# A mixture-of-experts stage: the first two products from fp32 to three f32r passes, weights streamed as 1 MB pieces, expert loop unrolled

## The chip, the cores and the metric

The kernel runs on one core of one Trainium2 chip. The time is device time of that core in microseconds (us), from one launch. Runs of the kernel before gave 3224.14, 3227.23 and 3227.51 us; their median, 3227.23 us, is what the change is measured against.

## What is computed

A decoder of two layers over 1024 tokens of width 1024, all fp32. Each layer has a token mixer, a mixture of experts and a gated embedding. The change touches the mixture of experts alone. There, each token goes to 2 of 32 experts; the 2048 assignments are sorted by expert and padded to blocks of 128 rows:

```python
buf_x = x_pad[buf_tok].reshape(n_blocks, MOE_BLOCK, D)      # D = 1024, MOE_BLOCK = 128
...
def expert_block(args):
    xb, e = args
    return (jax.nn.silu(xb @ w1[e]) * (xb @ w3[e])) @ w2[e]  # w1, w3: 1024 x 512; w2: 512 x 1024
...
buf_y = lax.map(expert_block, (buf_x, block_expert)).reshape(R, D)
y = buf_y[dest] * g_sorted[:, None].astype(buf_y.dtype)
```

Each expert has three matrices of 2 MB (2,097,152 bytes) each, 6 MB in all, and there are 32 experts in each of the two layers.

## The kernel before

A layer's stage of experts (`stage_experts`, line 1145 on) has 32 blocks, one for each expert with up to 128 rows of its own, and after them "further" blocks for experts that got more than 128 rows, as many as the router's result says. Layer 0 runs 2 further blocks on this data, layer 1 none (the line of their transposes, L1449, has 16 instructions in all, 8 a block).

A block goes through these steps. GpSimd gathers up to 128 rows of x from DRAM by an indirect DMA (`gather`, L1206). TensorE transposes them (`turn_x`, L1226, 8 transposes), ScalarE and VectorE copy half of the result each to SBUF (L1264, L1269). TensorE multiplies with w1 and w3 (`products13`, L1236): 16 products of 128x128 by 128x512 in fp32, each of which is two TensorE instructions in the trace, so 32. ScalarE takes the silu of the first sum (L1274), VectorE multiplies with the second (`gate`, L1280). TensorE transposes the result (`turn_g`, L1243, 4 transposes), ScalarE copies it as a rounded high part `gT_hi` in fp32r (L1285) and VectorE subtracts to get the rest, `gT_lo` (L1289). ScalarE and VectorE split w2 in the same way into `w2_hi` and `w2_lo` (L1298, L1303; four pieces of 128x1024). TensorE then multiplies by w2 (`products2`) in 8 products, each in three fp32r passes, 24 instructions:

```python
def three_passes(nc, out, x, w, first, last):
    nc.tensor.matmul(out, x[0], w[0], start=first, stop=False)         # L353 hi * hi
    nc.tensor.matmul(out, x[0], w[1], start=False, stop=False)         # L354 hi * lo
    return nc.tensor.matmul(out, x[1], w[0], start=False, stop=last)   # L355 lo * hi
```

ScalarE and VectorE copy half of the sum each to SBUF (L1308, L1313) and GpSimd scatters the rows to DRAM (`scatter`, L1217).

The order is fixed by hand. TensorE, in its step for block b, runs products13(b), turn_x(b+1), products2(b-1), turn_g(b). ScalarE and VectorE have their own fixed order, and every engine runs its list in order. Every hand-over is a semaphore. SyncE issues the loads: a whole matrix (2 MB) at a time, into two buffers for each of w1, w3 and w2 (96 KB of a partition), when TensorE or the split has done with the buffer's last user. The loads of the first two experts, 12 MB, are issued at the start of the stage before (`load_first`, from `stage_route`). Blocks 4 and up (3 and up on the compute engines) run in hardware loops of two blocks a turn. A further block has its own code, which runs one step after the other in buffer 0.

Of the kernel before, what the change touches and what calls it, by code (L numbers as in the profile page):

```python
# [1117 lines left out]

class ExpertWeights:


    def __init__(self, core, name, w1, w3, w2):
        self.ctx = ctx = ExitStack()
        nc = core.nc
        self.buffers, self.loaded, self.source = {}, {}, {}
        for n, w, slots, width in (("w1", w1, KD, FE), ("w3", w3, KD, FE), ("w2", w2, KF, D)):
            self.buffers[n] = ctx.enter_context(nc.sbuf_tensor(f"{name}_{n}", [P, 2, slots, width], F32))
            self.loaded[n] = [nc.alloc_semaphore(f"{name}_{n}_in{u}") for u in range(2)]
            self.source[n] = w.rearrange("e (p k) f -> e p k f", p=P)

        def clear():
            nc.clear_and_free_semaphores([x for pair in self.loaded.values() for x in pair])
            nc.all_engine_barrier(sem_only=True)

        ctx.callback(clear)

    def load(self, sp, n, e, u):
        sp.dma_start(self.buffers[n][:, u], self.source[n][ds(e, 1)].squeeze(0)).then_inc(self.loaded[n][u], 16)

    def load_first(self, sp):  # L1140

        for e in range(2):
            for n in ("w1", "w3", "w2"):
                self.load(sp, n, e, e)


def stage_experts(core, name, xn_d, y_d, weights, slots, more):
# [6 lines left out]
    ctx, sb, ps, sem = stage_tools(core, name)  # L1154
    with ctx:
        w1_b, w3_b, w2_b = (weights.buffers[n] for n in ("w1", "w3", "w2"))
        token = sb("token", [P, NBC], I32)
        x_at = [sb(f"x_at{i}", [P, 1], I32) for i in range(2)]
        y_at = [sb(f"y_at{i}", [P, 1], I32) for i in range(2)]
        xg = sb("xg", [P, 2, D])  # L1160
        xgT = sb("xgT", [P, 2, KD, P])
        si = sb("si", [P, 2, FE])
        gg = sb("gg", [P, 2, FE])
        gT_hi, gT_lo = (sb(n, [P, 2, KF, P], F32R) for n in ("gT_hi", "gT_lo"))
        w2_hi, w2_lo = (sb(n, [P, KF, D], F32R) for n in ("w2_hi", "w2_lo"))
        yo = sb("yo", [P, 2, D])
        px = ps("px", [P, 2, BANK])
        ph = ps("ph", [P, 2, BANK])
        pt = ps("pt", [P, BANK])
        py = ps("py", [P, 2, BANK])  # L1170


# [4 lines left out]
        def body_semaphores(kind):  # L1177
            names = ("x_at_set", "y_at_set", "x_turned", "xT_act", "xT_dve", "h1_sum", "h3_sum",
                     "silu_ready", "g_ready", "g_turned", "gT_hi", "gT_ready", "w2_hi", "w2_split", "y_sum", "y_act", "y_dve", "yo_free")

            of_buffers = ("x_in", "y_out")
            loads = {f"{n}_in": weights.loaded[n] if kind == "first" else [sem(f"{kind}_{n}_in")] for n in ("w1", "w3", "w2")}
            return loads | {n: sem(f"{kind}_{n}") for n in names} | {n: [sem(f"{kind}_{n}{u}") for u in range(2 if kind == "first" else 1)] for n in of_buffers}

        first, further = body_semaphores("first"), body_semaphores("further")

        def wait(eng, s, value):

            if not isinstance(value, int) or value > 0:
                eng.wait_ge(s, value)  # L1190

        def pairs(eng, step, start, end):

            with eng.Fori(0, (end - start) // 2) as i:
                for n in range(start, start + 2):
                    step(i * 2 + n, n % 2, i + n // 2)

        def gather(pool, column, b, u, v, s):  # L1200
            wait(pool, s["x_turned"], b * 2 - 2)
            pool.wait_ge(tables, 1)
            nc.gpsimd.tensor_copy(x_at[u][:], token[:, ds(column, 1)]).then_inc(s["x_at_set"], 1)
            pool.wait_ge(s["x_at_set"], b + 1)
            pool.sem_inc(passed, 1)
            pool.indirect_dma_start(xg[:, u], None, xn_d, bass.IndirectOffsetOnAxis(ap=x_at[u][:], axis=0),  # L1206
                                    bounds_check=bound["x"], oob_is_err=False).then_inc(s["x_in"][u], 16)

        def scatter(pool, column, b, u, v, s):
            wait(pool, s["y_out"][u], v * 16)  # L1210
            pool.wait_ge(tables, 1)
            nc.gpsimd.tensor_copy(y_at[u][:], slots[:, ds(column, 1)]).then_inc(s["y_at_set"], 1)
            pool.wait_ge(s["y_at_set"], b + 1)
            pool.wait_ge(s["y_act"], b + 1)
            pool.wait_ge(s["y_dve"], b + 1)
            pool.sem_inc(passed, 1)
            pool.indirect_dma_start(y_d, bass.IndirectOffsetOnAxis(ap=y_at[u][:], axis=0), yo[:, u], None,  # L1217
                                    bounds_check=bound["y"], oob_is_err=False).then_inc(s["y_out"][u], 16)

        def turn_x(pe, b, u, v, s):  # L1220
            pe.wait_ge(s["x_in"][u], v * 16 + 16)
            wait(pe, s["xT_act"], b)
            wait(pe, s["xT_dve"], b)
            for half in range(2):
                for c in range(4):
                    last = nc.tensor.transpose(px[:, half, c * P:(c + 1) * P], xg[:, u, 4 * half + c::KD], core.ident[:])  # L1226
                last.then_inc(s["x_turned"], 1)

        def products13(pe, b, u, v, s):
            pe.wait_ge(s["xT_act"], b + 1)  # L1230
            pe.wait_ge(s["xT_dve"], b + 1)
            wait(pe, s["g_ready"], b)
            for i, w in enumerate((w1_b, w3_b)):
                pe.wait_ge(s[("w1_in", "w3_in")[i]][u], v * 16 + 16)
                for k in range(KD):
                    last = nc.tensor.matmul(ph[:, i], xgT[:, u, k], w[:, u, k], start=k == 0, stop=k == KD - 1)  # L1236
                last.then_inc(s[("h1_sum", "h3_sum")[i]], 1)

        def turn_g(pe, b, u, v, s):
            pe.wait_ge(s["g_ready"], b + 1)  # L1240
            wait(pe, s["gT_ready"], b)
            for c in range(KF):
                last = nc.tensor.transpose(pt[:, c * P:(c + 1) * P], gg[:, u, c::KF], core.ident[:])  # L1243
            last.then_inc(s["g_turned"], 1)

        def multiply2(pe, b, u, s):
            for half in range(2):
                cols = slice(half * BANK, (half + 1) * BANK)
                for k in range(KF):
                    if half == 0:  # L1250
                        pe.wait_ge(s["w2_split"], b * KF + k + 1)
                    last = three_passes(nc, py[:, half], (gT_hi[:, u, k], gT_lo[:, u, k]), (w2_hi[:, k, cols], w2_lo[:, k, cols]), k == 0, k == KF - 1)
            return last

        def products2(pe, b, u, v, s):
            pe.wait_ge(s["gT_ready"], b + 1)
            wait(pe, s["y_act"], b)
            wait(pe, s["y_dve"], b)
            multiply2(pe, b, u, s).then_inc(s["y_sum"], 1)

        def keep_x_act(act, b, u, v, s):
            act.wait_ge(s["x_turned"], b * 2 + 1)
            wait(act, s["h3_sum"], b - 1)
            nc.scalar.copy(xgT[:, u, 0:4], px[:, 0].rearrange("p (k n) -> p k n", n=P)).then_inc(s["xT_act"], 1)  # L1264

        def keep_x_dve(dve, b, u, v, s):
            dve.wait_ge(s["x_turned"], b * 2 + 2)
            wait(dve, s["h3_sum"], b - 1)
            nc.vector.tensor_copy(xgT[:, u, 4:8], px[:, 1].rearrange("p (k n) -> p k n", n=P)).then_inc(s["xT_dve"], 1)  # L1269

        def silu(act, b, u, v, s):
            act.wait_ge(s["h1_sum"], b + 1)
            wait(act, s["g_ready"], b - 1)
            nc.scalar.activation(si[:, u], ph[:, 0], ACT.Silu).then_inc(s["silu_ready"], 1)  # L1274

        def gate(dve, b, u, v, s):
            dve.wait_ge(s["silu_ready"], b + 1)
            dve.wait_ge(s["h3_sum"], b + 1)
            wait(dve, s["g_turned"], b - 1)
            nc.vector.tensor_tensor(gg[:, u], ph[:, 1], si[:, u], ALU.mult).then_inc(s["g_ready"], 1)  # L1280

        def keep_g_hi(act, b, u, v, s):
            act.wait_ge(s["g_turned"], b + 1)
            wait(act, s["y_sum"], b - 1)
            nc.scalar.copy(gT_hi[:, u], pt[:].rearrange("p (k n) -> p k n", n=P)).then_inc(s["gT_hi"], 1)  # L1285
# [10 lines left out]
        def split_w2_hi(u, s):  # L1296
            for k in range(KF):
                nc.scalar.copy(w2_hi[:, k], w2_b[:, u, k]).then_inc(s["w2_hi"], 1)  # L1298
# [976 lines left out]
```

## Time and profile before

| what | value |
|---|---|
| median of 3 runs | 3227.23 us (3224.14 to 3227.51) |
| span of the profiled execution, first to last instruction | 3225.5 us |
| TensorE's granted clock, mean over the span | 0.941 of full |
| TensorE matmul busy | 2885.4 us, 89% |
| TensorE weight load busy | 1872.9 us, 58% |
| VectorE busy | 1327.1 us, 41% |
| ScalarE busy | 977.9 us, 30% |
| GpSimd busy | 277.4 us, 9% |
| DMA queue of SyncE | 539.86 MB, 43.8% of the 16 engines' span |

The profile comes from one execution; its span lies 1.7 us under the median of the runs. Spans of matmuls overlap, because TensorE begins one while the one before still drains, so the mean length of a matmul is longer than the distance between two. The DMA share is the mean busy share of the core's 16 DMA engines. The stages of experts lie at about 705 to 1442 us (layer 0) and 2346 to 3025 us (layer 1).

### The profile page before, as it was taken

What the parts mean: (1) busy time and instruction counts of PE and PEld (TensorE: products, weight loads), DVE (VectorE), ACT (ScalarE), POOL (GpSimd) and SP (SyncE); (2) the same over time, 40 slices, a digit from 0 to 9 for tenths busy, and PEclk for the clock granted to TensorE, in tenths of its full rate; (3) what the DMA queues carried; (4) which work ended last, traced back from release to release, by engine and by line L of the source; (5) the groups of instructions that cost most, each with busy time, mean ns of one, the idle gap of its engine ahead of it and who ended that gap; (6) DMA issues with size and microseconds to landing.
All of it is one profiled execution on the core that took longest, in us unless ns stands there. A gap on an engine that the chain in (4) does not pass through costs nothing. (4 is left out here: it accounts for less than half of the span.)

```text
span 3225.5 us, 31252 instructions
## 1 busy us (share of the span) xinstructions
PE 2885.4 (89%) x10770; PEld 1872.9 (58%) x10770; DVE 1327.1 (41%) x2557; ACT 977.9 (30%) x1631; POOL 277.4 (9%) x304
## 2 busy tenths in 40 slices
PE   6999899959999999964989995999689999999478
PEld 5888777745555555543745443557545555555356
DVE  3112144353333333326245887753533333333353
ACT  4222111112222222214134554552222222222333
POOL 0000000001111111102000001000011111111200
PEclk8999999979999999986999997999889999999789
DMA  3222252158888888725011000001468888888321
GB/s 135 101 101 102 72 194 79 41 234 332 329 330 334 331 333 324 286 85 189 1 37 53 27 1 9 1 1 52 190 254 335 324 325 328 333 335 335 122 82 53
DMA packets 107571, 574.74 MB, mean 178 GB/s; under 512 B 25424, under 2 KB 37584, under 8 KB 79696
## 3 DMA queue, kind: packets, MB, share of 16 engines
q1 hardware_dynamic: 88176, 539.86, 43.8%
q0 software_dynamic: 19296, 33.60, 3.0%
q8 instruction: 58, 0.95, 0.1%
q14 instruction: 41, 0.34, 0.0%
HBM read 546.12 MB, written 63.96 MB: 189 GB/s over the span
## 5 line engine op out<-in xcount | busy, mean ns | idle before, releaser
L1236 PE MATMUL exp_ph<-experts_w,exp_xgT 128*128 128x512 f32 x2048 | 893.1, 594 | 1.9 <-issue 1.7
L1236 PEld LDWEIGHTS exp_ph<-experts_w,exp_xgT 128*128 128x128 f32 x2048 | 386.4, 191 | 463.8 <-issue 463.8
L1303 DVE TENSOR_TENSOR exp_w_lo<-experts_w,exp_w_hi 128x1024 fp32r<-128x1024 f32 x264 | 306.2, 1220 | 18.8 <-ACT exp_w_hi L1298 18.8
L1298 ACT CAST exp_w_hi<-experts_w 128x1024 fp32r<-128x1024 f32 x264 | 257.1, 1054 | 1.7 <-DMA experts_w<-in_moe_w 1.7
L1280 DVE TENSOR_TENSOR exp_gg<-exp_ph,exp_si 128x512 f32<-128x512 f32 x64 | 44.3, 692 | 502.2 <-issue 454.6
L1656 PE MATMUL proj_pp<-at_in_chunks,at_xT 128*128 128x512 f32 (+1 forms) x640 | 239.8, 528 | 1.6 <-PEq L105 1.6
L353 PE MATMUL exp_py<-exp_w_hi,exp_gT_hi 128*128 128x512 f32 x528 | 216.0, 409 | 9.1 <-DVE exp_w_lo L1303 6.0
L355 PE MATMUL exp_py<-exp_w_hi,exp_gT_lo 128*128 128x512 f32 x528 | 209.0, 396 | 0.0
L354 PE MATMUL exp_py<-exp_w_lo,exp_gT_hi 128*128 128x512 f32 x528 | 208.2, 394 | 0.0
L353 PE MATMUL gin_pu<-gin_hi,mix_hi 128*128 128x512 f32 x512 | 200.1, 391 | 3.6 <-DVE gin_lo L432 3.6
L354 PE MATMUL gin_pu<-gin_lo,mix_hi 128*128 128x512 f32 x512 | 200.0, 391 | 0.0
L355 PE MATMUL gin_pu<-gin_hi,mix_lo 128*128 128x512 f32 x512 | 199.9, 390 | 0.0
L1264 ACT COPY exp_xgT<-exp_px 128x512 f32<-128x512 f32 x64 | 37.5, 586 | 477.5 <-PE exp_px L1226 477.5
L1656 PEld LDWEIGHTS proj_pp<-at_in_chunks,at_xT 128*128 128x128 f32 x640 | 109.8, 191 | 109.7 <-issue 109.7
L1313 DVE COPY exp_yo<-exp_py 128x512 f32<-128x512 f32 x64 | 44.3, 692 | 306.8 <-PE exp_py L355 306.8
L1217 POOL DMA_INDIRECT pair_rows<-exp_yo,exp_y_at x64 | 65.0, 1016 | 1090.7 <-DVE exp_yo L1313 1090.7
L1308 ACT COPY exp_yo<-exp_py 128x512 f32<-128x512 f32 x64 | 37.5, 586 | 354.8 <-PE exp_py L355 354.8
L344 PE MATMUL pn_turned<-ident,pn_xn 128*128 128x128 f32 x128 | 31.5, 426 | 105.9 <-DVE pn_xn L297 105.9
L353 PEld LDWEIGHTS exp_py<-exp_w_hi,exp_gT_hi 128*128 128x128 f32 x528 | 100.7, 191 | 30.8 <-issue 10.1
L432 DVE TENSOR_TENSOR gin_lo<-gm_in_chunks,gin_hi 128x512 fp32r<-128x512 f32 x64 | 43.5, 690 | 179.3 <-ACT gin_hi L413 179.3
L355 PEld LDWEIGHTS exp_py<-exp_w_hi,exp_gT_lo 128*128 128x128 f32 x528 | 100.5, 190 | 22.7
L353 PE MATMUL pe_pg<-pe_wg_hi,ple_hi 128*128 128x512 f32 x256 | 110.6, 432 | 3.0 <-DVE pe_wg_lo L836 3.0
(324 smaller groups left out, 4372.0 us busy)
## 6 DMA issues: line engine op xcount, KB each, us to landing
experts_w<-in_moe_w SPq DMA_DIRECT2D x198, 2048.0 KB, 8.1
gm_in_chunks<-in_a_w_in SPq DMA_DIRECT2D x8, 2048.0 KB, 8.7
gmlp_rows<-gin_act_out SPq DMA_DIRECT2D x64, 256.0 KB, 2.0
pn_y<-pair_rows SPq DMA_DIRECT2D x16, 1024.0 KB, 6.0
gout_v<-gmlp_rows SPq DMA_DIRECT2D x16, 512.0 KB, 5.0
gout_u<-gmlp_rows SPq DMA_DIRECT2D x16, 512.0 KB, 3.9
gout_raw<-in_a_w_out SPq DMA_DIRECT2D x16, 512.0 KB, 8.7
xn_rows<-ffn_xn SPq DMA_DIRECT2D x16, 512.0 KB, 2.6
```

Of the source, the lines that this page charges most:

```text
L353: nc.tensor.matmul(out, x[0], w[0], start=first, stop=False)
L354: nc.tensor.matmul(out, x[0], w[1], start=False, stop=False)
L355: return nc.tensor.matmul(out, x[1], w[0], start=False, stop=last)
L432: nc.vector.tensor_tensor(lo[:, c % 2, k], raw[:, c % 2, k], hi[:, c % 2, k].bitcast(F32), ALU.subtract).then_inc(lo_ready, 1)
L1217: pool.indirect_dma_start(y_d, bass.IndirectOffsetOnAxis(ap=y_at[u][:], axis=0), yo[:, u], None, bounds_check=bound["y"], oob_is_err=False ...
L1236: last = nc.tensor.matmul(ph[:, i], xgT[:, u, k], w[:, u, k], start=k == 0, stop=k == KD - 1)
L1264: nc.scalar.copy(xgT[:, u, 0:4], px[:, 0].rearrange("p (k n) -> p k n", n=P)).then_inc(s["xT_act"], 1)
L1280: nc.vector.tensor_tensor(gg[:, u], ph[:, 1], si[:, u], ALU.mult).then_inc(s["g_ready"], 1)
L1298: nc.scalar.copy(w2_hi[:, k], w2_b[:, u, k]).then_inc(s["w2_hi"], 1)
L1303: nc.vector.tensor_tensor(w2_lo[:, k], w2_b[:, u, k], w2_hi[:, k].bitcast(F32), ALU.subtract).then_inc(s["w2_split"], 1)
L1313: nc.vector.tensor_copy(yo[:, u, BANK:D], py[:, 1]).then_inc(s["y_dve"], 1)
L1656: last = nc.tensor.matmul(pp[:, j % 2, 0:width(j)], xT[:, k, t * P:(t + 1) * P], w_b[:, i % 2, k, 0:width(j)], start=k == 0, stop=k == KD - 1)
```

## The change

The products with w1 and w3 are done as three fp32r passes, as those with w2 already were. So x, too, is split into `xT_hi` (ScalarE) and `xT_lo` (VectorE), and all of w1, w3 and w2 go through the split. All weights come in as 1 MB pieces (128 partitions of 8 KB, half a matrix each) in one ring of 7 raw buffers; each piece is split as one instruction on ScalarE and one on VectorE (128x2048 elements) into a ring of 5 pairs `w_hi`, `w_lo`. `USES` lists the pieces in the order in which TensorE uses them. The 32 blocks are written out, with no loop. ScalarE alone copies the sum y (128x1024 at once) and x's high part. GpSimd takes its indices straight from the table, without a copy to a small buffer first. Before the stage, 7 pieces (7 MB) are loaded ahead where it was 12 MB.

```diff
+PIECES = 6
+PIECE = 2048
+RAW = 7
+SPLIT = 5
+USES = [(b - (q > 3), q) for b in range(NE + 1) for q in range(PIECES) if (0 if q < 4 else 1) <= b < NE + (q > 3)]
...
+    def load(self, sp, s):
+        sp.dma_start(self.raw[:, s % RAW], self.piece(*USES[s])).then_inc(self.loaded[s % RAW], 16)
...
     def load_first(self, sp):
...
+        for s in range(RAW):
+            self.load(sp, s)
...
+            for k in range(4):
+                kk = q % 2 * 4 + k
+                last = three_passes(nc, ph[:, q // 2], (xT_hi[:, kk], xT_lo[:, kk]), (columns(w_hi, slot, q, k), columns(w_lo, slot, q, k)), kk == 0, kk == KD - 1)
...
+        def copy_w_hi(source, slot):
+            return nc.scalar.copy(w_hi[:, slot], raw[:, source])
+
+        def take_w_lo(source, slot):
+            return nc.vector.tensor_tensor(w_lo[:, slot], raw[:, source], w_hi[:, slot].bitcast(F32), ALU.subtract)
...
             def _(sp):
...
+                for s in range(RAW, NS):
+                    sp.wait_ge(first["w_lo"], s - RAW + 1)
+                    weights.load(sp, s)
...
             def _(pool):
...
+                for b in range(2, NE):
+                    gather(b)
+                    scatter(b - 2)
...
             def _(pe):
...
+                def use(b, q):
+                    s = place(b, q)
+                    pe.wait_ge(first["w_lo"], s + 1)
+                    (products13 if q < 4 else products2)(q, s % SPLIT).then_inc(first["w_used"], 1)
+
+                turn(0)
+                for b in range(NE + 1):
+                    if b < NE:
+                        pe.wait_ge(first["xT_lo"], b + 1)
+                        if b:
+                            pe.wait_ge(first["silu_ready"], b)
+                        use(b, 0)
+                        use(b, 1)
+                        if b:
+                            pe.wait_ge(first["g_ready"], b)
+                        use(b, 2)
+                        use(b, 3)
+                    if b < NE - 1:
+                        turn(b + 1)
+                    if b:
+                        pe.wait_ge(first["gT_lo"], b)
+                        if b > 1:
+                            pe.wait_ge(first["y_ready"], b - 1)
+                        use(b - 1, 4)
+                        use(b - 1, 5)
+                    if b < NE:
+                        pe.wait_ge(first["g_ready"], b + 1)
+                        turn_g().then_inc(first["g_turned"], 1)
...
             def _(act):
...
+                    act.wait_ge(weights.loaded[s % RAW], 16 * (s // RAW + 1))
+                    if s >= SPLIT:
+                        act.wait_ge(first["w_used"], s - SPLIT + 1)
+                    copy_w_hi(s % RAW, s % SPLIT).then_inc(first["w_hi"], 1)
...
+                for s in range(4):
+                    split(s)
+                keep_x(0)
+                for b in range(NE):
+                    s = place(b, 0)
+                    split(s + 4)
+                    split(s + 5)
+                    act.wait_ge(first["w_used"], place(b, 1) + 1)
+                    if b:
+                        act.wait_ge(first["g_ready"], b)
+                    nc.scalar.activation(si[:], ph[:, 0], ACT.Silu).then_inc(first["silu_ready"], 1)
+                    split(s + 6)
+                    split(s + 7)
+                    if b:
+                        split(s + 8)
+                    if b < NE - 1:
+                        keep_x(b + 1)
+                    if b:
+                        split(s + 9)
+                        keep_y(b - 1)
+                    act.wait_ge(first["g_turned"], b + 1)
+                    copy_g_hi().then_inc(first["gT_hi"], 1)
+                keep_y(NE - 1)
...
+                for s in range(4):
+                    split(s)
+                keep_x(0)
+                for b in range(NE):
+                    s = place(b, 0)
+                    for n in range(4, 8):
+                        split(s + n)
+                    dve.wait_ge(first["silu_ready"], b + 1)
+                    dve.wait_ge(first["w_used"], place(b, 3) + 1)
+                    nc.vector.tensor_tensor(gg[:], ph[:, 1], si[:], ALU.mult).then_inc(first["g_ready"], 1)
+                    if b:
+                        split(s + 8)
+                    if b < NE - 1:
+                        keep_x(b + 1)
+                    if b:
+                        split(s + 9)
+                    dve.wait_ge(first["gT_hi"], b + 1)
+                    take_g_lo().then_inc(first["gT_lo"], 1)
```

In a further block, ScalarE and VectorE split pieces 0 and 1, then take x's parts, then split 2 and 3, then silu and gate, with pieces 4 and 5 split on VectorE after the gate and before `gT_lo`. Piece 0 of a further block waits until all pieces of the block before have been used.

## Rows read from the trace of the kernel before

**Rows 1.** Instruction groups, 740:1340 us (29 blocks): line, op, count | busy us, mean ns | idle
```profile
L1236 PE MATMUL exp_ph<-experts_w,exp_xgT 128*128 128x512 f32 x937 | 407.1, 592 | 0.0
L1303 DVE TENSOR_TENSOR exp_w_lo<-experts_w,exp_w_hi 128x1024 fp32r<-128x1024 f32 x116 | 134.6, 1220 | 7.3 <-ACT exp_w_hi L1298 7.3
L1298 ACT CAST exp_w_hi<-experts_w 128x1024 fp32r<-128x1024 f32 x116 | 113.0, 1053 | 0.0
L353 PE MATMUL exp_py<-exp_w_hi,exp_gT_hi 128*128 128x512 f32 x232 | 93.4, 403 | 0.0
...
L1206 POOL DMA_INDIRECT exp_xg<-xn_rows,exp_x_at x29 | 35.5, 1223 | 22.9 <-POOL exp_x_at L1203 22.9
...
L1280 DVE TENSOR_TENSOR exp_gg<-exp_ph,exp_si 128x512 f32<-128x512 f32 x29 | 20.1, 692 | 220.1 <-issue 212.1 <-PE exp_ph L1236 8.0
...
L1285 ACT CAST exp_gT_hi<-exp_pt 128x512 fp32r<-128x512 f32 x29 | 17.2, 592 | 0.0
```

**Rows 2.** Waits of SyncE's queue, 740:1340 us: total, times, longest us
```profile
SPq L1138 <- PE exp_ph L1236: 532.6, 57, 12.7
```

**Rows 3.** Timeline of TensorE, one block and the first of the next: start us, length
```profile
1019.40 13.90 PE L1236 MATMUL exp_ph<-experts_w,exp_xgT 128*128 128x512 f32 x32
1033.13 1.04 PE L1226 MATMUL exp_px<-ident,exp_xg 128*128 128x128 f32 x8
1033.93 0.48 PE L353 MATMUL exp_py<-exp_w_hi,exp_gT_hi 128*128 128x512 f32 x1
1034.24 0.40 PE L354 MATMUL exp_py<-exp_w_lo,exp_gT_hi 128*128 128x512 f32 x1
...
1039.51 0.63 PE L1243 MATMUL exp_pt<-ident,exp_gg 128*128 128x128 f32 x4
1039.98 1.02 PE L1236 MATMUL exp_ph<-experts_w,exp_xgT 128*128 128x512 f32 x2
```

**Rows 4.** Windows: busy us (count) of each engine, clock, DMA share, GB/s
```profile
731.21:1348.68 617.47, 617.47 (x2041) 358.57 (x2041) 221.78 (x240) 180.91 (x240) 91.51 (x116) 1.00 0.86 331
...
150.00:200.00 50.00, 50.00 (x222) 41.44 (x221) 6.23 (x9) 9.86 (x18) 0.00 (x0) 1.00 0.24 90
...
690.00:700.00 10.00, 0.00 (x0) 0.00 (x0) 9.42 (x20) 0.00 (x0) 0.00 (x0) 0.50 1.01 433
...
1456.00:1468.00 12.00, 0.00 (x0) 0.00 (x0) 3.66 (x5) 7.01 (x10) 8.05 (x3) 0.50 1.01 408
```

**Rows 5.** DMA issues, 740:1340 us and 1360:1440 us (second row): median us to landing
```profile
exp_xg<-xn_rows,exp_x_at POOLq DMA_INDIRECT x29, 4.4
...
exp_xg<-xn_rows,exp_x_at POOLq DMA_INDIRECT x2, 2.8
```

**Rows 6.** Timeline of TensorE and VectorE, start of layer 0's experts
```profile
704.68 0.19 DVE L1493 TENSOR_SCALAR exp_token<-slots 128x48 int32<-128x48 int32 x1 [1.32 <-PEq L890]
...
711.31 1.98 PE L1226 MATMUL exp_px<-ident,exp_xg 128*128 128x128 f32 x8 [9.16 <-DMA exp_xg<-xn_rows,exp_x_at]
714.11 15.37 PE L1236 MATMUL exp_ph<-experts_w,exp_xgT 128*128 128x512 f32 x32 [0.83 <-issue]
...
731.21 13.97 PE L1236 MATMUL exp_ph<-experts_w,exp_xgT 128*128 128x512 f32 x32
```

**Rows 7.** Timeline of TensorE: block 31, then the first further block
```profile
1348.68 13.90 PE L1236 MATMUL exp_ph<-experts_w,exp_xgT 128*128 128x512 f32 x32
...
1371.51 0.47 PE L353 MATMUL exp_py<-exp_w_hi,exp_gT_hi 128*128 128x512 f32 x1 [2.98 <-DVE exp_w_lo L1303]
...
1381.61 1.22 PE L1449 MATMUL exp_px<-ident,exp_xg 128*128 128x128 f32 x8 [2.50 <-issue]
1383.65 16.81 PE L1437 MATMUL exp_ph<-experts_w,exp_xgT 128*128 128x512 f32 x32 [0.83 <-ACT exp_xgT L1476]
```

**Rows 8.** DMA queues of the instructions, 100:330 us: packets, MB, share of 16 engines
```profile
q8 instruction: 8, 0.13, 0.2%
q14 instruction: 2, 0.02, 0.0%
```

More of the change, by code:

```diff
@@ L1177, in body_semaphores @@
         def body_semaphores(kind):
[L1178 to L1183, printed above, removed]
@@ L1185, in stage_experts @@
-        first, further = body_semaphores("first"), body_semaphores("further")
[L1187 to L1223, printed above, removed]
-            for half in range(2):
[L1225 to L1237, printed above, removed]
@@ L1271, in silu @@
[L1271 to L1285, printed above, removed]
@@ new lines, in body_semaphores, with columns @@
+            return {n: sem(f"{kind}_{n}") for n in names}
+        first, further = body_semaphores("first"), body_semaphores("further")
+        x_in, y_out = ([sem(f"{n}{u}") for u in range(2)] for n in ("x_in", "y_out"))
+        more_in = [sem(f"more_in{q}") for q in range(PIECES)]
+        more_x_in, more_y_out = sem("more_x_in"), sem("more_y_out")
+        def columns(x, slot, q, k, half=0):
+            width = FE if q < 4 else D
+            first_column = k * width + half * BANK
+            return x[:, slot, first_column:first_column + BANK]
@@ new lines, in turn_x, with products13, products2 @@
+        def turn_x(u):
+            for k in range(KD):
+                last = nc.tensor.transpose(px[:, k * P:(k + 1) * P], xg[:, u, k::KD], core.ident[:])
+            return last
+        def products13(q, slot):
+            for k in range(4):
+                kk = q % 2 * 4 + k
+                last = three_passes(nc, ph[:, q // 2], (xT_hi[:, kk], xT_lo[:, kk]), (columns(w_hi, slot, q, k), columns(w_lo, slot, q, k)), kk == 0, kk == KD - 1)
+            return last
+        def products2(q, slot):
+            for half in range(2):
+                for k in range(2):
+                    kk = q % 2 * 2 + k
+                    last = three_passes(nc, py[:, half * BANK:(half + 1) * BANK], (gT_hi[:, kk], gT_lo[:, kk]), (columns(w_hi, slot, q, k, half), columns(w_lo, slot, q, k, half)), kk == 0, kk == KF - 1)
+            return last
@@ L1352, in _ @@
                     e = sp.value_load(more[0:1, 0:1], min_val=0, max_val=NE - 1)
-                    for n, done, each in served:
-                        more_load(e, n, first[done], (NE - 1) * each)
+                    for q in range(PIECES):
+                        sp.wait_ge(first["w_lo"], max(s for s in range(NS) if s % RAW == q) + 1)
+                        more_load(e, q)
                 with sp.Fori(1, N_MORE) as j:
@@ L1357, in _ @@
                         e = sp.value_load(more[0:1, ds(j, 1)], min_val=0, max_val=NE - 1)
-                        for n, done, each in served:
-                            more_load(e, n, further[done], j * each)
+                        for q in range(PIECES):
+                            sp.wait_ge(further["w_lo"], j * PIECES + (q - PIECES + 1))
+                            more_load(e, q)
             @block.gpsimd
@@ L1385, in _ @@
+                pool.wait_ge(first["x_turned"], NE - 1)
                 more_gather(0)
                 for b in (NE - 2, NE - 1):
-                    scatter(pool, b, b, b % 2, b // 2, first)
-                for done in first["y_out"]:
+                    scatter(b)
+                for done in y_out:
                     pool.wait_ge(done, 16 * NE // 2)
@@ L1446, in turn_x_now, with turn @@
-                def turn_x_now(pe):
-                    for half in range(2):
-                        for c in range(4):
-                            last = nc.tensor.transpose(px[:, half, c * P:(c + 1) * P], xg[:, 0, 4 * half + c::KD], core.ident[:])
-                        last.then_inc(further["x_turned"], 1)
+                def turn(b):
+                    pe.wait_ge(x_in[b % 2], 16 * (b // 2 + 1))
+                    if b:
+                        pe.wait_ge(first["xT_lo"], b)
+                    turn_x(b % 2).then_inc(first["x_turned"], 1)
@@ new lines, in _ @@
+                pe.wait_ge(first["y_ready"], NE)
+                pe.sem_inc(further["w_used"], PIECES)
+                def more_step(j):
+                    pe.wait_ge(more_x_in, j * 16 + 16)
+                    turn_x(0).then_inc(further["x_turned"], 1)
+                    pe.wait_ge(further["xT_lo"], j + 1)
+                    for q in range(4):
+                        pe.wait_ge(further["w_lo"], j * PIECES + q + 1)
+                        products13(q, q).then_inc(further["w_used"], 1)
+                    pe.wait_ge(further["g_ready"], j + 1)
+                    turn_g().then_inc(further["g_turned"], 1)
+                    pe.wait_ge(further["gT_lo"], j + 1)
+                    for q in range(4, PIECES):
+                        pe.wait_ge(further["w_lo"], j * PIECES + q + 1)
+                        products2(q, q % SPLIT).then_inc(further["w_used"], 1)
```

291 lines of the change are left out of this document (106 added, 185 removed).

## The prediction

> **What bounds the kernel now.** I read the instruction groups of the experts' steady state first. In 600 us TensorE's products with w1 and w3 took 407.1 us and had no idle time before them; nor had the w2 passes [rows 1]. The windows view shows TensorE busy in all of 617.47 us at full clock, VectorE in 36% and ScalarE in 29% of them [rows 4]. The wait table of SyncE's queue settles whether the loads are the bound: SyncE stood 532.6 us waiting for TensorE to free a buffer [rows 2], so the DMA waits for TensorE and not the reverse. The timeline gives the length of a block: block 1 begins at 731.21 and block 31 at 1348.68 [rows 6, 7], so 30 blocks at 20.58 us. Within one block [rows 3]: 32 fp32 instructions, 1033.13 - 1019.40 = 13.73 us (0.429 each); 8 transposes 0.80; 24 f32r passes, 1039.51 - 1033.93 = 5.58; 4 transposes 0.47.
>
> **The change, part by part.** *Passes instead of fp32.* One fp32 product costs 2 x 0.429 = 0.858 us. A pass must be counted by the distance between two, not by its mean length of 0.403 [rows 1], in which two overlap. The stage of long three-pass streams runs 222 in 50 us, 0.225 each [rows 4]; the first after transposes takes 0.31 [rows 3]. Three passes are 0.68, so a product saves 0.18. A block then needs 72 x 0.225 = 16.2, twice 0.08 for a first pass, 0.80 and 0.47 for the transposes: 17.7 us. That saves 2.9 a block if nothing else is late.
>
> *The splits.* All six pieces of a block now pass ScalarE and VectorE. On VectorE 512 columns take 0.692 and 1024 take 1.220 [rows 1]; the added 0.53 for 512 more gives 2.28 for 2048. On ScalarE 0.592 and 1.053 give 1.98, and 1.05 for x or y. VectorE's sum for a block is 6 x 2.28 + 1.22 (x low part) + 2 x 0.69 (gate, g low part) = 16.3 us; ScalarE's 6 x 1.98 + 2 x 1.05 + 2 x 0.6 = 15.2. Both are under 17.7, VectorE by only 8%, and each runs its list in order, so I followed one block, t = 0 at its first product. Pieces are used until 2.8, 5.5, 8.2 and 10.95, the transposes of x end at 11.75, the w2 pieces at 14.5 and 17.2, turn_g at 17.7. ScalarE's silu waits for the second piece (5.7), and behind it stand the splits of two pieces, done at 8.2 and 10.3; VectorE follows them to 10.5 and 12.8, makes the gate until 13.5, splits s+8 until 15.8 and then takes x's low part of the next block until 17.0. TensorE needs that at 17.7. Slack 0.7 us, the tightest hand-over of the loop. The gate (13.5, needed at 17.2) and the weights (each piece ready over 5 us before its use) have room. At VectorE's dearer end, 2 x 1.220 = 2.44 for a split, the chain still ends at 17.5.
>
> *The loads.* A block moves 331 GB/s x 20.58 us = 6.81 MB [rows 4]; at 17.7 us this asks for 385 GB/s. With 16 KB a partition and nothing else running but VectorE, the engines gave 433 at a share of 1.01; with 8 KB a partition, as the new pieces have, beside other loads, 408 [rows 4]. So a block's transfers take 15.7 to 16.7 us. A dearer bound comes from the steady state itself: share 0.86 of 20.58 us is 17.7 us of packet time per block [rows 4], exactly the new block; with the factor 433/408 for the smaller pieces it would be 18.8. I take 16.7, the row of the same piece size, and keep 18.8 for the range. The ring gives a piece some 15 us from its issue (VectorE has split the piece 7 earlier) to its split; smaller pieces and an extra issue each are hidden by that.
>
> The Trainium skill (DMA: Bandwidth & Descriptors, "Specifications") gives a core about 358 GB/s from HBM, against a fabric ceiling of 435. This speaks against the change; here the trace disagrees with it, with 433 over 10 us and 408 over 12 us [rows 4], both read from DRAM. By the page the block would take 6.81 / 358 = 19.0 us, and the sum would come out some 80 us longer, an estimate.
>
> *The gather.* It follows the scatter directly, without index copies. y is ready 0.8 us into the next block; scatter and gather issue in about 1.2 each and rows land 4.4 us after an issue under load [rows 1, 5]: 6.4, needed at 10.95. No cost.
>
> *Start.* Before, the first product began at 714.11 and block 1 at 731.21 [rows 6]. Now VectorE splits four pieces before x: from about 704.7, when VectorE's first instruction of the stage ran [rows 6], the first high part is ready at 706.7, four low parts end at 715.7, x's at 716.9, and TensorE begins at 717.0, 2.9 late. The first three passes run at half clock, as the first block did (15.37 against 13.90 [rows 6, 7]). In block 0 the gate stands behind the splits of pieces 4 to 7, of which two wait for TensorE's first two pieces: about 731.8 instead of 729.5, and x of block 1 is ready at 733.0. So block 1 begins 1.9 us later than before. The 7 MB ahead need 17 us at 433 GB/s, well inside the stage before, which held 12 MB.
>
> *End.* After block 31 the last w2 products waited 2.98 for the split, and began at 1371.51 at half clock; TensorE's last ended at 1381.61 - 2.50 = 1379.1 [rows 7]: 30.4 us from block 31's start, 31.1 with the y copy. Now the splits are done before and only gT's two copies stand in between, 1.5 us: 10.95 + 5.5 + 0.5 + 1.5 + 5.6 + 1.25 for the whole y copy on ScalarE = 25.3, with half a us for the clock 25.8. Saved 5.3.
>
> *Further blocks*, two in layer 0, none in layer 1. There the splits are not hidden. Before, products began 2.04 us after the transposes [rows 7]; now two splits on both engines and x's two parts come first, 7.9 us: 5.9 lost. After the gate, VectorE splits pieces 4 and 5 (4.5 us) ahead of gT_lo, of which the transposes and ScalarE's copy hide 1.5: 3.0 lost. Whole y copy 0.4 lost, products 2.8 saved. That is 6.5 a block; with the clock falling in the longer pauses (16.81 against 13.90 us for the same 32 instructions after one [rows 7]) about 8.5, 17 for both.
>
> *Sum.* A layer: 30 x 2.88 = 86.4, less 1.9 at the start, plus 5.3 at the end: 90. Two layers less 17: 163 us. The profiled execution's span is 3225.5; 3225.5 - 163 = 3062.5, and the runs' median lies 1.7 above the span: **3064 us**.
>
> **The rivals.** *A: the loads become the bound.* For it: 385 GB/s is 94% of 408, and by packet time there is no reserve at all. Against it: with SyncE waiting for buffers nearly all the time the engines never had to show what they can do, and twice they showed over 400. A block of 18.8 us costs 1.1 x 62 = 68: 3132; something between, 18.2, gives 3095. The page's 358 GB/s belongs to this case. The further blocks and start stay as worked out. Chance 0.29, as the share and the peaks disagree.
>
> *B: the chain through ScalarE and VectorE binds*: hand-overs longer than I took, or an instruction of 2048 columns dearer than its two halves. Each 0.1 us past the slack of 0.7 costs 6.2 us. Five hand-overs at 0.25 more each (+1.25) and dear splits (+0.5) give a block of 18.8, again 3130; the middle is 3095. Against it: VectorE's instructions are steady (1.22 mean) and the slack takes in the dear split. Chance 0.13.
>
> *C: slower than before, by instruction fetch.* 32 blocks written out must be fetched while the DMA engines are full, where a loop was there already. In the long unrolled three-pass stage 10 packets came in 230 us [rows 8], with 222 passes in 50 us [rows 4]: one packet for about 102 matmuls. A new block has 84: 53 packets in both layers. If TensorE waits for each as long as a transfer on another queue takes under load, 4.4 us [rows 5], that is 233 us and the kernel ends at 3297. It decides from 163 / 53 = 3.1 us a packet. Against it: that unrolled stage was busy 50.00 of 50.00 us [rows 4], though its DMA share was 0.24 only. Chance 0.04. The Trainium skill (Runtime: NRT & Kernel Launch, "Instruction fetch mechanics") says that the sequencer fetches the next page while it executes the current one, which would leave C at no cost; no run so far shows it under a full DMA.
>
> **How the numbers follow.** TensorE stays the bound with a block of 17.5 to 18.0 us: chance 0.53, its own range 3045 to 3085. A 0.29, B 0.13, C 0.04, and 0.01 for no change. The range 3045 to 3130 leaves out C, the upper ends of A and B and a block under 17.4. A time within 0.2% (6 us) is about what a measurement of this kernel cannot tell from no change. Faster 0.94, same 0.01, slower 0.05.
>
> **What would show it.** In the profile after: block starts 17.7 us apart with TensorE's clock at 1.00 and no idle time ahead of L353; a wait of the first pass of a block for x's low part speaks for B; ScalarE waiting for the weights' DMA at a share near 1.0 for A; TensorE idle with no releaser at odd places for C. VectorE should be near 92%, DMA near 385 GB/s. I am wrong above all if the sustained DMA rate in the stage is under 385.

## The result, and the profile after

| kernel | median of 4 runs, us | lowest to highest |
|---|---|---|
| before | 3227.37 | 3224.14 to 3227.96 |
| after | 3144.07 | 3139.00 to 3149.60 |

The ratio is 0.9745 (0.9731 to 0.9759): faster by 2.5%. The forecast was 3064 us, range 3045 to 3130: the sign was right, the size was not. The spans fell by 3225.5 - 3143.0 = 82.5 us, where 163 were expected.

First the steady state. The windows view of the kernel after has the columns of [rows 4].

```profile
900.00:1000.00 100.00, 95.70 (x446) 78.60 (x444) 85.24 (x49) 75.86 (x54) 10.88 (x10) 1.00 0.97 366
1000.00:1100.00 100.00, 93.55 (x431) 78.41 (x432) 81.07 (x46) 72.47 (x51) 10.86 (x10) 0.97 0.89 340
1100.00:1200.00 100.00, 95.92 (x451) 79.51 (x450) 85.94 (x50) 76.20 (x55) 10.87 (x10) 1.00 0.97 374
1200.00:1300.00 100.00, 99.06 (x465) 82.56 (x464) 89.29 (x51) 80.40 (x57) 13.04 (x12) 1.00 0.97 364
```

TensorE is no longer busy all the time, as it was in [rows 4]: 93.6 to 99.1 of 100 us. The DMA share is 0.97 in most rows. A reader who stops here will say that the loads have become the bound. The waits say something else (kernel after, 800 to 1200 us: total, times, longest us; the first row is of SyncE's queue).

```profile
SPq L1152 <- DVE exp_w_lo L1244: 354.5, 125, 8.9
...
PEld exp_px L1205 <- DMA exp_xg<-xn_rows,exp_token: 27.0, 12, 4.2
PE exp_px L1205 <- DMA exp_xg<-xn_rows,exp_token: 21.9, 12, 3.8
```

Nobody waits for the DMA of the weights. (SyncE still waits most of the time for a free buffer, as in [rows 2]; the fourth experiment shows that this by itself says nothing on the loads.) TensorE waits for one thing: the gathered rows of x. It does so in 12 of some 22 blocks. The timeline of TensorE shows a late block and, behind it, an undisturbed one.

```profile
1003.41 1.97 PE L1205 MATMUL exp_px<-ident,exp_xg 128*128 128x128 f32 x8 [3.64 <-DMA exp_xg<-xn_rows,exp_token]
1005.04 0.77 PE L353 MATMUL exp_py<-exp_w_hi,exp_gT_hi 128*128 128x512 f32 x1
...
1006.47 0.46 PE L353 MATMUL exp_py<-exp_w_hi,exp_gT_hi 128*128 128x512 f32 x1
...
1011.74 0.48 PE L353 MATMUL exp_ph<-exp_w_hi,exp_xT_hi 128*128 128x512 f32 x1
...
1022.74 1.05 PE L1205 MATMUL exp_px<-ident,exp_xg 128*128 128x128 f32 x8
1023.55 0.47 PE L353 MATMUL exp_py<-exp_w_hi,exp_gT_hi 128*128 128x512 f32 x1
...
1024.33 0.39 PE L353 MATMUL exp_py<-exp_w_hi,exp_gT_hi 128*128 128x512 f32 x1
...
1029.12 0.63 PE L1225 MATMUL exp_pt<-ident,exp_gg 128*128 128x128 f32 x4
1029.51 0.48 PE L353 MATMUL exp_ph<-exp_w_hi,exp_xT_hi 128*128 128x512 f32 x1
```

The undisturbed block takes 1029.51 - 1011.74 = 17.77 us (20.58 before). The late one loses 3.64 us in the wait. After the pause TensorE works at a granted clock of 0.50 (the 1.2 GHz level) for the next 3 us: from the transposes to the fourth pass it takes 1006.47 - 1003.41 = 3.06 us, against 1024.33 - 1022.74 = 1.59 in the undisturbed block. Now GpSimd's timeline at the start of that undisturbed block.

```profile
1012.84 1.15 POOL L1290 DMA_INDIRECT pair_rows<-exp_yo,slots  x1 [20.64 <-ACT exp_yo L1409]
1014.30 1.02 POOL L1285 DMA_INDIRECT exp_xg<-xn_rows,exp_token  x1 [0.30 <-issue]
```

GpSimd waits for y, issues the scatter, and then the gather for the next block, 1014.30 - 1011.74 = 2.56 us into the block. TensorE wants the rows at 1022.74, so they have 8.44 us. The DMA issues of 760 to 1300 us answer to [rows 5] (count, KB each where one size, median us to landing):

```profile
experts_raw<-in_moe_w SPq DMA_DIRECT2D x171, 1024.0 KB, 7.3
pair_rows<-exp_yo,slots POOLq DMA_INDIRECT x28, 8.3
exp_xg<-xn_rows,exp_token POOLq DMA_INDIRECT x28, 8.4
```

A gather now takes 8.4 us, not 4.4. Its median is the room it has; over the whole kernel it ranges from 3.4 to 12.4 us, against 2.3 to 6.3 before. So about every second block is late. From the first scatter of layer 0 to its 30th are 551.43 us, and 29 blocks of 17.77 make 515.3: 36.1 us lost. In layer 1 it is 34.2. Of these 70.3 us, 26.3 and 21.1 are TensorE's 27 waits for the rows. The rest follows them: nine of these waits have a stretch at a clock of 0.50 behind them, as the one above, and the others lose a few tenths of a us beyond their length.

The start of layer 0's experts answers to [rows 6] (timeline of all engines).

```profile
706.45 8.90 DVE L1244 TENSOR_TENSOR exp_w_lo<-experts_raw,exp_w_hi 128x2048 fp32r<-128x2048 f32 x4 [1.71 <-ACT exp_w_hi L1241]
706.80 3.02 POOL L1285 DMA_INDIRECT exp_xg<-xn_rows,exp_token  x1 [0.29 <-POOL exp_xg L1294]
...
715.40 1.97 PE L1205 MATMUL exp_px<-ident,exp_xg 128*128 128x128 f32 x8 [13.39 <-DMA exp_xg<-xn_rows,exp_token]
...
718.45 1.23 DVE L1232 TENSOR_TENSOR exp_xT_lo<-exp_px,exp_xT_hi 128x1024 fp32r<-128x1024 f32 x1 [3.11 <-ACT exp_xT_hi L1229]
719.73 0.79 PE L353 MATMUL exp_ph<-exp_w_hi,exp_xT_hi 128*128 128x512 f32 x1 [2.36 <-DVE exp_xT_lo L1232]
```

VectorE's four splits end at 715.35, as forecast (715.7). But the rows of x came only then: the gather took GpSimd 3.02 us instead of 1.2, and the transposes began at 715.40 instead of 711.31 [rows 6]. So x's own low part came after them, and the first product began at 719.73, not at 717.0. Block 1 began at 736.42 (forecast 733.1), with another 0.38 us of idle time ahead of it and a mean clock of 0.69 in its first 5.6 us. The first scatter is some 5 us later than the forecast's times put it.

The further blocks of layer 0 answer to the second half of [rows 7] (TensorE's timeline).

```profile
1342.62 0.79 PE L353 MATMUL exp_ph<-exp_w_hi,exp_xT_hi 128*128 128x512 f32 x1 [5.08 <-DVE exp_xT_lo L1232]
...
1362.12 0.79 PE L353 MATMUL exp_py<-exp_w_hi,exp_gT_hi 128*128 128x512 f32 x1 [4.33 <-DVE exp_gT_lo L1238]
...
1377.84 0.79 PE L353 MATMUL exp_ph<-exp_w_hi,exp_xT_hi 128*128 128x512 f32 x1 [7.75 <-DVE exp_xT_lo L1232]
```

From the last regular scatter to the last further one are 72.2 us (1334.86 to 1407.09), 57.6 before: 14.6 lost, where 17 were forecast. Together: 70.3 for late gathers, about 10 for the two starts, 4 for a block of 17.77 instead of 17.7, less 2.4 for the further blocks, make some 82, against 80 us between forecast and result.

### The profile page after: what moved, and what is told of

The parts are those of the page before. It is cut to its first block and busy times, and to the rows that moved or that the text cites. A ratio compares the mean times of both kernels' runs of the same rounds, so it can differ in the third digit from the quotient of the medians.

```text
span 3143.0 us, 31625 instructions
## 1 busy us (share of the span) xinstructions
PE 2725.7 (87%) x11824; PEld 2081.5 (66%) x11826; DVE 1892.5 (60%) x2623; ACT 1520.2 (48%) x1763; POOL 227.6 (7%) x176
## 5 line engine op out<-in xcount | busy, mean ns | idle before, releaser
L1244 DVE TENSOR_TENSOR exp_w_lo<-experts_raw,exp_w_hi 128x2048 fp32r<-128x2048 f32 x396 | 900.2, 2289 | 210.7 <-ACT exp_w_hi L1241 208.2
L1241 ACT CAST exp_w_hi<-experts_raw 128x2048 fp32r<-128x2048 f32 x396 | 754.0, 1911 | 216.1 <-PE exp_py L355 86.2
L353 PE MATMUL exp_ph<-exp_w_hi,exp_xT_hi 128*128 128x512 f32 x1056 | 422.3, 400 | 18.3 <-DVE exp_xT_lo L1232 18.3
L355 PE MATMUL exp_ph<-exp_w_hi,exp_xT_lo 128*128 128x512 f32 x1056 | 415.7, 394 | 0.0
L354 PE MATMUL exp_ph<-exp_w_lo,exp_xT_hi 128*128 128x512 f32 x1056 | 415.2, 393 | 0.0
L353 PEld LDWEIGHTS exp_ph<-exp_w_hi,exp_xT_hi 128*128 128x128 f32 x1056 | 201.9, 191 | 59.8 <-issue 13.2
L355 PEld LDWEIGHTS exp_ph<-exp_w_hi,exp_xT_lo 128*128 128x128 f32 x1056 | 200.7, 190 | 43.3
L354 PEld LDWEIGHTS exp_ph<-exp_w_lo,exp_xT_hi 128*128 128x128 f32 x1056 | 201.3, 191 | 40.2
L1290 POOL DMA_INDIRECT pair_rows<-exp_yo,slots x64 | 73.4, 1147 | 1072.5 <-ACT exp_yo L1409 1072.5
L1205 PE MATMUL exp_px<-ident,exp_xg 128*128 128x128 f32 x528 | 78.8, 296 | 76.7 <-DMA exp_xg<-xn_rows,exp_token 73.7
```

What stands on the lines that cost most here:

```text
L1205: last = nc.tensor.transpose(px[:, k * P:(k + 1) * P], xg[:, u, k::KD], core.ident[:])
L1241: return nc.scalar.copy(w_hi[:, slot], raw[:, source])
L1244: return nc.vector.tensor_tensor(w_lo[:, slot], raw[:, source], w_hi[:, slot].bitcast(F32), ALU.subtract)
L1290: pool.indirect_dma_start(y_d, bass.IndirectOffsetOnAxis(ap=slots[:, b:b + 1], axis=0), yo[:, b % 2], None, bounds_check=bound["y"], oob_i ...
```

## The experiments

Two theories stood against each other. **G**: the gather is late because it is issued late and lands slowly; give it more time and nothing else is in the way. **A**, the rival: the loads are the bound, and the late gather is only where it shows. Two more questions follow from G: why the landing takes twice as long (the rate of the loads, their depth, that is how many are on their way at a time, or their lack of pauses), and how far the loads are from being the bound.

**1. The gather ahead of the scatter.** GpSimd issues the gather for block b before it waits for y of block b - 3.

```diff
-                for b in range(2, NE):
+                gather(2)
+                for b in range(3, NE):
                     gather(b)
-                    scatter(b - 2)
+                    scatter(b - 3)
+                scatter(NE - 3)
```

> GpSimd issues gather(b) ahead of scatter(b-3) instead of behind it, so a block's rows are asked for one block (some 17.8 us) earlier. Theory G (the gather, 8.1 us to landing where 4.4 was taken, comes too late for the transposes of x and TensorE stands idle): no idle time ahead of the transposes in the steady state, all blocks 17.8 us as the undisturbed ones are, 36 us saved in layer 0 and 34 in layer 1: 3144 - 70 = about 3074 us. Rival A (the loads are the bound, and the wait for x only takes the blame): the weights come late instead, ScalarE's splits wait for the DMA of the weights, 3135 to 3150 us.

Measured: 3074.85 us (3072.02 to 3077.74), ratio to the kernel before 0.9531 (0.9515 to 0.9547). A window of the steady state, and the issues of 760 to 1300 us:

```profile
760.00:1250.00 490.00, 490.00 (x2318) 410.65 (x2318) 440.55 (x249) 392.27 (x277) 59.06 (x54) 1.00 0.98 383
```

```profile
experts_raw<-in_moe_w SPq DMA_DIRECT2D x177, 1024.0 KB, 9.3
pair_rows<-exp_yo,slots POOLq DMA_INDIRECT x31, 8.9
exp_xg<-xn_rows,exp_token POOLq DMA_INDIRECT x27, 11.0
```

TensorE is busy in 490.00 of 490.00 us, every block takes 17.77, and the loads run at 383 GB/s. The gather now lands even later, 11.0 us after its issue, and nobody waits for it. Theory G stands, and A as the cause of the lost time falls: the same loads at a higher rate are enough. One moved line is worth 69.2 us, as much as the 70.3 counted above.

**2. Fewer loads ahead.** SyncE may be at most 5 pieces ahead of the split, not 7.

```diff
-                    sp.wait_ge(first["w_lo"], s - RAW + 1)
+                    sp.wait_ge(first["w_lo"], s - RAW + 3)
```

> A load of a piece is issued when the piece 5 before it has been split instead of 7, so that at most 5 pieces are on their way; all else as in the changed kernel. If the backlog of weight pieces sets how long a gather takes (depth), its landing falls from 8.1 to about 6 us, most waits of TensorE for x go, and the time falls to about 3090 us. If it is set by how full the DMA engines are on the whole (level), the landing stays near 8 and the time at 3135 to 3150. If 5 pieces are too few, ScalarE waits for weights and the time rises above 3150.

Measured: 3138.26 us (3135.20 to 3159.01), ratio 0.9723 (0.9707 to 0.9739). In 760 to 1250 us the gather's median is 8.4 and the piece's 7.3, as in the kernel after (the profile is of the longest of the five runs). This is inconclusive, by its design: a piece lands 7.3 us after issue and one is used every 17.77 / 6 = 2.96 us, so about 2.5 are on the way at a time, and the kernel after has at most 4 on the way in this window. A limit of 5 changes nothing. Whether 2 pieces on the way would let the gather through was not tried.

**3. The fp32 products back, the new stream kept.** The products with w1 and w3 are single fp32 products of the high parts; their low parts are computed but left out of the product.

```diff
-                last = three_passes(nc, ph[:, q // 2], (xT_hi[:, kk], xT_lo[:, kk]), (columns(w_hi, slot, q, k), columns(w_lo, slot, q, k)), kk == 0, kk == KD - 1)
+                last = nc.tensor.matmul(ph[:, q // 2], xT_hi[:, kk].bitcast(F32), columns(w_hi, slot, q, k).bitcast(F32), start=kk == 0, stop=kk == KD - 1)
```

> The products with w1 and w3 go back to fp32 (on the rounded high parts alone, so the low parts of x, w1 and w3 are left out of the result); the ring, the splits and the unrolled blocks stay. A block should take 20.6 us again, as before, with no idle time on TensorE, since x has 11.3 us from its gather's issue to its use; the time about 3227 + 20 (start and further blocks) = 3235 to 3255 us. The landing of the gather tells depth from level: with 7 pieces ahead as in the changed kernel but only 331 GB/s asked, depth says still about 8 us, level says 4.5 to 5.5.

Measured: 3262.21 us (one run), 7 above the top of what was expected, and 37 above the 3225.31 of the kernel before beside it. The blocks take 20.55 us as before; the two starts cost 8.3 and 7.1 more and the two further blocks 19.3. What matters here is the gather. The loads run at 332 GB/s, the rate of [rows 4] before (331), and yet it lands after 7.3 us, not 4.4. So the mean rate does not set it; by what was expected, this speaks for the depth. But the windows of 2 us in which a gather was on its way differ too: first three of the kernel before, 2 us after an issue of the gather,

```profile
1025.23:1027.23 2.00, 2.00 (x6) 0.86 (x5) 0.58 (x1) 0.60 (x1) 0.00 (x0) 1.00 0.26 86
1045.80:1047.80 2.00, 2.00 (x6) 0.85 (x5) 0.60 (x1) 0.60 (x1) 0.00 (x0) 1.00 0.24 92
...
1004.67:1006.67 2.00, 2.00 (x6) 0.88 (x5) 0.57 (x1) 0.60 (x1) 0.00 (x0) 1.00 0.86 346
```

then two of this experiment,

```profile
1035.90:1037.90 2.00, 2.00 (x6) 0.80 (x6) 1.73 (x2) 1.13 (x1) 0.00 (x0) 1.00 0.83 312
1037.90:1039.90 2.00, 2.00 (x6) 0.93 (x5) 1.46 (x1) 1.39 (x2) 0.00 (x0) 1.00 0.99 352
```

and one of the kernel after.

```profile
1016.30:1018.30 2.00, 2.00 (x11) 1.65 (x10) 2.00 (x2) 1.25 (x3) 0.00 (x0) 1.00 0.88 326
```

Before, the loads of 2 MB came in bursts with pauses, and most gathers met a pause: in the same window behind each of the 29 gathers of 740 to 1340 us the share has a median of 0.43 (0.19 to 0.91), where the stage's mean is 0.86. In this experiment it is 0.89 (0.81 to 0.96), so the stream of 1 MB pieces leaves no such pause. That the lost pause makes the gather slow is not shown by this. The three gathers of the kernel before that met a share of 0.86 or more, the third window among them, still landed after 4.6 to 6.3 us. And the mean number of loads on their way (760 to 1250 us, from their issues and landings) goes the same way as the landing: 1.4 in the kernel before, 1.9 here, 2.3 in the kernel after, 3.1 in the first experiment. No run changes one of the two alone.

**4. Where the loads' own limit lies.** Early gather as in the first experiment, and the low part of all weights left out: two passes a product, no splits of weights on VectorE, and every wait on `w_lo` is one on `w_hi`.

```diff
+        def two_passes(out, x, w, start, stop):
+            nc.tensor.matmul(out, x[0], w, start=start, stop=False)
+            return nc.tensor.matmul(out, x[1], w, start=False, stop=stop)
```

> As with the early gather, but the low part of all weights is left out of the computation: no split on VectorE and two passes instead of three, 48 passes or about 12.3 us of TensorE a block, ScalarE 15.2 us, VectorE 2.6. This shows what the loads with 8 KB a partition can do at the least. If they carry 408 GB/s as in the rows of the kernel before, a block takes 16.7 us, the time about 3144 - 70 - 62 = 3010; if only the 358 to 374 GB/s of the changed kernel's stage, 18.2 to 19.0 us and 3100 to 3150, with ScalarE waiting for the weights; if the DMA has still more room, ScalarE binds at 15.2 to 16 us and the time is under 2990.

Measured: 2975.84 us (one run). The window, and ScalarE's wait in 800 to 1200 us:

```profile
760.00:1250.00 490.00, 404.92 (x1722) 331.31 (x1721) 75.51 (x87) 400.18 (x289) 57.97 (x58) 0.90 0.99 394
```

```profile
ACT exp_w_hi L1245 <- DMA experts_raw<-in_moe_w: 73.8, 49, 1.9
```

Here the loads do bind: TensorE is idle for 85 of 490 us, ScalarE waits for the weights' DMA, a piece lands after 17.9 us, and the share is 0.99. The sustained rate is 394 GB/s, between two of the cases expected, and a block takes 17.3 us. So A was near: the loads' own limit lies 0.5 us, 3%, under the 17.77 us of TensorE's block. The whole time can't be compared with the sum, as the start, the end and the further blocks have no low parts to wait for either; it lies in the band that was given to ScalarE as the bound, but the waits show the loads. SyncE's queue in the same 400 us:

```profile
SPq L1152 <- ACT exp_w_hi L1245: 352.3, 139, 3.4
```

It waits for a free buffer as long as in the kernel after (354.5), though here the loads bind. Every load but the first 7 is issued as soon as its buffer comes free, so this wait does not tell whether the loads are the bound. What does is whether an engine waits for their DMA: nobody in the kernel after and in the first experiment, ScalarE here.

**5. Half the bytes, late gather.** Order as in the kernel after; of every piece of the 32 blocks past the first 7 only the first half is loaded, so half of these weights' values are stale.

```diff
-                    weights.load(sp, s)
+                    sp.dma_start(raw[:, s % RAW, 0:PIECE // 2], weights.piece(*USES[s])[:, 0:PIECE // 2]).then_inc(weights.loaded[s % RAW], 16)
```

> The order of the changed kernel with its late gather, but of every piece after the first 7 only the first half is loaded (the rest of the buffer keeps old data, so half of the weights are left out of the result). If the weights' traffic is what holds the gather up, its landing falls to 4 to 5 us as in the kernel before, TensorE waits for x no more, all blocks take 17.8 us and the time is 3144 - 70 = about 3074, as with the early gather. Rival: GpSimd or VectorE's many splits hold it up (the indices read without a copy, GpSimd slowed beside VectorE); then the landing stays near 8 and the time near 3140.

Measured: 3073.92 us (3068.78 to 3074.79), ratio 0.9518 (0.9502 to 0.9534), with TensorE busy all the time. Window and issues:

```profile
760.00:1250.00 490.00, 490.00 (x2319) 410.74 (x2318) 439.36 (x247) 392.76 (x276) 60.01 (x56) 1.00 0.66 207
```

```profile
exp_xg<-xn_rows,exp_token POOLq DMA_INDIRECT x28, 5.0
```

GpSimd, VectorE and the order are those of the kernel after; only the weights' traffic is halved, and the gather lands in 5.0 us. So that traffic is what holds it up. (With the bytes the share falls, to 0.66, and the loads on their way, to 1.4, so this does not tell the two apart.) That it meets the first experiment to 1 us, by the other way, closes the account of the steady state.

**6. Everything early.** The first experiment's order; besides, the first gather goes between the two clears of its buffers, x of block 0 is split after three pieces and not four, and in the further blocks the splits of pieces 1 to 5 come right behind x and ahead of the gate.

```diff
-                for s in range(4):
+                for s in range(3):
...
+                split(3)
...
-                    more_split(4)
-                    more_split(5)
...
+                    for q in range(1, PIECES):
+                        more_split(q)
```

> The early gather, and two reorderings more. Start: the first gather goes out between the two clears of its buffers, and x of block 0 is split after three pieces and not after four. Further blocks: piece 0, then x, then the other pieces, with pieces 4 and 5 split ahead of the gate. If the 3.02 us of GpSimd's first gather, against 1.02 in the steady state, come from VectorE's splits beside it, the gather now takes about 1 us and x lands at about 710 instead of 714.6: some 5 us saved in each layer. Each further block should save 2.3 ahead of its first product and 4 to 5 after the gate, some 13 us for both. Together 3075 - 10 - 13 = about 3052 us. If the start is held by the DMA alone, 3060.

Measured: 3045.93 us (3044.82 to 3047.64), ratio 0.9438 (0.9422 to 0.9453): the fastest version, 28.9 us under the first experiment. Its start (timeline):

```profile
705.49 1.21 POOL L1285 DMA_INDIRECT exp_xg<-xn_rows,exp_token  x1 [0.29 <-POOL exp_xg L1294]
...
709.90 1.97 PE L1205 MATMUL exp_px<-ident,exp_xg 128*128 128x128 f32 x8 [8.31 <-DMA exp_xg<-xn_rows,exp_token]
...
714.23 0.79 PE L353 MATMUL exp_ph<-exp_w_hi,exp_xT_hi 128*128 128x512 f32 x1 [2.36 <-DVE exp_xT_lo L1232]
```

Issued before VectorE's first split, the gather takes GpSimd 1.21 us, and the first product begins at 714.23, where the kernel before had it. Counted from the stage's first clear, the first scatter comes 5.9 us earlier than in the first experiment in layer 0 and 5.7 in layer 1. The two further blocks take 58.2 us from scatter to scatter instead of 72.5, so 14.3 less, and the wait for the low part of g falls from 4.33 to 1.48. 5.9 + 5.7 + 14.3 = 25.9 of the 28.9 us.

## Why the prediction was right in its sign and wrong in its size

**The step that failed is the gather**: "rows land 4.4 us after an issue under load ...: 6.4, needed at 10.95. No cost." The hand-over was followed nearly rightly: the issue, put at 2.0 us into the block, begins at 2.56, and the rows are wanted at 11.0. The duration was carried over wrongly. The 4.4 us of [rows 5] were taken as "under load", in a stage with a mean share of 0.86 [rows 4]; but behind the gather's issue the share had a median of 0.43. The change itself put more loads on their way at a time and took the pauses away; which of the two made the landing longer stays open, and that it is the weights' traffic is shown by the fifth experiment. At 8.4 us, with up to 12.4, "needed at 10.95" no longer holds, and it cost 70 us. The gather got no dearer end, as the splits and the loads did, and no rival of its own. None of the three rivals was what happened.

**What bounds the kernel before**: TensorE, as said, which was busy in 617.47 of 617.47 us. That SyncE's wait for a buffer "settles" it does not hold: SyncE waits 352 of 400 us in the fourth experiment too, where the loads are the bound.

**TensorE's block**: forecast 17.7 us, measured 17.77 where nothing is late. Counting passes by the distance between two (0.225) and not by their length was right. The 0.07 us is worth 4 us over the kernel.

**The chain through ScalarE and VectorE** (rival B): right. In the undisturbed block the gate runs at 1024.43, the next split until 1027.3 and x's low part until 1028.45, used at 1029.51: 1.1 us of slack, against 0.7. The split groups of the page answer to the second row of [rows 1]:

```profile
L1244 DVE TENSOR_TENSOR exp_w_lo<-experts_raw,exp_w_hi 128x2048 fp32r<-128x2048 f32 x396 | 900.2, 2289 | 210.7 <-ACT exp_w_hi L1241 208.2
L1241 ACT CAST exp_w_hi<-experts_raw 128x2048 fp32r<-128x2048 f32 x396 | 754.0, 1911 | 216.1 <-PE exp_py L355 86.2
```

2.29 and 1.91 us, forecast 2.28 and 1.98.

**The loads** (rival A): not the bound, but nearer than the sum had it: 17.3 us a block in the fourth experiment, against 16.7. The 408 GB/s of [rows 4] was a peak over 12 us; 394 is what the stream sustains. The Trainium skill (DMA: Bandwidth & Descriptors, "Specifications") gives a core about 358 GB/s from HBM, as half of what a stack gives two cores. This kernel runs on one core, and its engines moved more: 383 GB/s (first experiment) and 394 (fourth) over 490 us. So that figure was no bound here.

**Instruction fetch** (rival C): no such wait was seen. The page of the kernel after has, for the whole span (packets, MB, share):

```profile
q8 instruction: 95, 1.56, 0.2%
q14 instruction: 55, 0.45, 0.0%
```

These are 150 packets, 51 more than before, where 53 were forecast. With the gather out of the way TensorE was busy in 490.00 of 490.00 us at a DMA share of 0.98. The Trainium skill (Runtime: NRT & Kernel Launch, "Instruction fetch mechanics") says that the next page is fetched while the current one executes; the trace agrees, as TensorE never stood still.

**Start**: sized at 1.9 us a layer, and about 5 more by the first scatter. The splits ahead of x were counted, and their 715.35 was right; what they do to GpSimd's gather, 3.02 us beside them instead of 1.2, and to the landing of its rows, was not.

**End and further blocks**: block 31 of the kernel after takes 25.7 us from its first product to the end of y in layer 1, and 27.3 in layer 0, where the clock over the last products is 0.77; 25.8 were forecast. The two further blocks lost 14.6, 17 forecast.

With the gather out of the way the sum was near: 3074.85 against 3064, of which the start is about 10, the blocks 4 and the further blocks -2.

## What to carry to other kernels

A transfer's latency belongs to what the DMA engines do in just those microseconds: read the share in windows of 2 us behind its issue, in many blocks, and count the loads on their way, instead of taking the stage's mean. When a change makes loads continuous, give every small transfer that shares the engines its own row for "needed at" and a dearer end; here 4.4 us became 8.4, and 12.4 at worst. A small gather on which the next step depends is issued before the wait for the step's results, not behind it; here that one order was worth 69 us of 3144. A DMA share of 0.97 does not yet make the loads the bound, and a queue that waits for buffers does not clear them: it waited 354 of 400 us where they were not the bound and 352 where they were. Ask whether an engine waits for their DMA.

## What the runs showed of the hardware that was not expected

The same gather of 128 rows of 4 KB landed after 4.4 us (median) beside 2 MB loads at 331 GB/s, and after 7.3 beside 1 MB pieces at 332. Beside pieces at 357 it took 8.4, beside 383 (first experiment) 11.0, and beside half pieces at 207 it took 5.0.

GpSimd's indirect DMA took 3.02 us when it was issued while VectorE's row of splits was already running (706.80 above; 3.11 at 1310.51 in the same trace, 3.02 in the fifth experiment), but 1.02 in the steady state, where it is issued in a pause of VectorE of 1.1 us (1014.30, with the next split at 1014.88), and 1.21 when moved ahead of the splits. In all runs, when a split runs at its issue, it takes what is left of that split and 0.9 to 1.1 us more: 3.02 with 1.94 left, 1.69 with 0.81, 3.11 with 2.19, and 1.22 with 0.30 in the kernel before. In the fourth experiment, with no splits on VectorE, all 68 gathers took 1.0 to 1.2. So GpSimd's issue waits for the split to end. The Trainium skill (SBUF — State Buffer, "Who interferes with whom") says that a VectorE instruction with two inputs in SBUF contends with a GpSimd instruction that reads SBUF, and that the order of issue decides who waits; the split is such an instruction, and these times agree with it. That it is such a shared path on which GpSimd waits was not measured by itself.
